# Fox attention, probabilities times values: high and low probabilities of a block pass the high values in one matmul, and the two halves are added on VectorE

**Profile.** The page is one execution under the profiler, slowest core; times in us unless marked ns, Lnnn a source line. Parts: engine busy times, 40 slices in busy tenths (PEclk is TensorE's granted clock), DMA queues, the critical chain, the costliest instruction groups (busy, mean ns, idle before and its releaser), DMA issues. The chain is left out here.

```text
span 532.6 us, 10287 instructions; the slowest of 8 cores (521.4 to 532.6 us)
## 1 busy us (share of the span) xinstructions
PE 503.5 (95%) x4043; PEld 482.6 (91%) x4043; DVE 350.7 (66%) x684; ACT 217.5 (41%) x441; POOL 118.9 (22%) x202
## 2 busy tenths in 40 slices
PE   6998999999999999989999998999999997999981
PEld 2998999999999999989998998999999975899981
DVE  5895656465665744147798876666886875879644
ACT  4632213133322233144555554556465564666200
POOL 1041322222221413057810200121133131000103
PEclk9999999999999999989999997999999997899995
DMA  7849595959687574999999976448866898456002
GB/s 222 299 65 155 158 101 156 151 175 189 135 133 123 104 99 77 161 230 261 249 303 256 339 214 162 126 133 237 223 181 188 241 195 265 156 205 198 1 2 80
DMA packets 51596, 92.53 MB, mean 174 GB/s; under 512 B 8174, under 2 KB 34246, under 8 KB 50524
## 3 DMA queue, kind: packets, MB, share of 16 engines
q1 hardware_dynamic: 49372, 89.28, 70.0%
q0 software_dynamic: 2176, 2.60, 2.2%
HBM read 70.34 MB, written 19.72 MB: 169 GB/s over the span
## 5 line engine op out<-in xcount | busy, mean ns | idle before, releaser
L668 PE MATMUL bank<-sb_own_h_hi,sb_w_hi 128*128 128x260 f32 (+1 forms) x320 | 94.7, 296 | 0.0
L1358 DVE TENSOR_TENSOR sb_w_lo<-sb_w_raw,sb_w_hi 128x1024 fp32r<-128x1024 f32 x64 | 78.1, 1221 | 23.9 <-ACT sb_w_hi L1075 23.8
L669 PE MATMUL bank<-sb_own_h_lo,sb_w_hi 128*128 128x260 f32 (+1 forms) x320 | 93.1, 291 | 0.0
L670 PE MATMUL bank<-sb_own_h_hi,sb_w_lo 128*128 128x260 f32 (+1 forms) x320 | 93.1, 291 | 0.0
L668 PE MATMUL bank<-sb_wv_hi,sb_h_hi 128*128 128x256 f32 (+3 forms) x272 | 79.6, 293 | 2.4 <-DVE sb_h_lo L1365 2.4
L670 PE MATMUL bank<-sb_wv_hi,sb_h_lo 128*128 128x256 f32 (+3 forms) x272 | 77.9, 286 | 0.0
L669 PE MATMUL bank<-sb_wv_lo,sb_h_hi 128*128 128x256 f32 (+3 forms) x272 | 77.6, 285 | 0.0
L1075 ACT ACTIVATE sb_w_hi<-sb_w_raw 128x1024 fp32r<-128x1024 f32 x64 | 67.8, 1059 | 21.2 <-PE bank L670 15.9
L668 PE MATMUL bank<-sb_h_hi,sb_wk_hi 128*128 128x256 f32 (+1 forms) x256 | 73.0, 285 | 1.8 <-DVE sb_h_lo L1365 1.8
L669 PE MATMUL bank<-sb_h_lo,sb_wk_hi 128*128 128x256 f32 (+1 forms) x256 | 73.7, 288 | 0.0
L670 PE MATMUL bank<-sb_h_hi,sb_wk_lo 128*128 128x256 f32 (+1 forms) x256 | 73.3, 286 | 0.0
(11 more groups left out here) (268 smaller groups left out, 1181.3 us busy)
## 6 DMA issues: line engine op xcount, KB each, us to landing
sb_w_raw<-w_tiles SPq DMA_DIRECT2D x67, 512.0 KB, 8.3
sb_x<-x SPq DMA_DIRECT2D x16, 512.0 KB, 7.5
d_values_hi<-sb_v_stage_hi SPq DMA_DIRECT2D x8, 528.0 KB, 8.8
d_values_lo<-sb_v_stage_lo SPq DMA_DIRECT2D x8, 528.0 KB, 13.0
sb_values_hi<-d_values_hi SPq DMA_DIRECT2D x8, 528.0 KB, 7.4
sb_values_lo<-d_values_lo SPq DMA_DIRECT2D x8, 528.0 KB, 8.9
sb_k_main<-d_keys_hi SPq DMA_DIRECT2D x8, 512.0 KB
sb_k_cross<-d_keys_lo SPq DMA_DIRECT2D x8, 512.0 KB, 8.5
```

The lines of the kernel that those rows point to most:

```text
L668: pe.matmul(out, w[0], x[0], start=first, stop=False)
L669: pe.matmul(out, w[0], x[1], start=False, stop=False)
L670: return pe.matmul(out, w[1], x[0], start=False, stop=last)
L1358: dve.tensor_tensor(lo, raw_of(n)[0][:, :, :], hi.bitcast(F32), ALU.subtract).then_inc(w_lo, 1)
```

**Timings so far.**

| what | before |
|---|---|
| time, median of 3 runs | 530.26 us (530.11 to 533.22) |
| the profiled execution's own time | 534.42 us |
| its span, slowest core (core 6) | 532.6 us |
| spans of the 8 cores | 521.4 to 532.6 us |
| mean granted TensorE clock, by core | 0.968 to 0.983 |
| TensorE matmul busy | 503.5 us (95%) |
| TensorE weight load busy | 482.6 us (91%) |
| VectorE busy | 350.7 us (66%) |
| ScalarE busy | 217.5 us (41%) |
| GpSimd busy | 118.9 us (22%) |

**Task.**

```python
def _fox_attention(q, k, v, cq, ck, q_offset):
    ...
    logits = jnp.einsum('bqhd,bkhd->bhqk', qblk, k) * scale
    logits = logits + cblk.swapaxes(1, 2)[..., None] - ck_t[:, :, None, :]
    logits = jnp.where(mask, logits, -jnp.inf)
    probs = jax.nn.softmax(logits, axis=-1)
    return jnp.einsum('bhqk,bkhd->bqhd', probs.astype(v.dtype), v)
```

**Change tried.** The high and the low probabilities of a unit lie side by side in one buffer. One matmul takes both through the high values, n queries each, and writes high x high to the first 256 columns of the head's bank and high x low to the second 256; a second matmul takes the high probabilities through the low values into the first half. Each block thus has two matmuls, of 2n and n columns, where it had three of n. ScalarE copies the first half out, and VectorE adds the second half to the copy, one group later in program order; what waited for the copy waits for the sum.

```diff
--- before.py
+++ after.py
@@ -323,8 +323,8 @@
     probs_at = at
 
     p32 = [sb(f"probs{i}", [P, GW], s_at + 4 * GW * i) for i in range(2)]
-    ph = [later(f"probs_hi{i}", [P, GW], F32R) for i in range(3)]
-    pl = [later(f"probs_lo{i}", [P, GW], F32R) for i in range(3)]
+    pair = [later(f"probs_pair{i}", [P, 2, GW], F32R) for i in range(3)]
+    ph, pl = ([of[:, x, :] for of in pair] for x in range(2))
     km_at = at
     km = [later(f"k_main{i}", [HR, SEQ], F32R) for i in range(3)]
     ks_at = at
@@ -438,6 +438,7 @@
     k_copied = sem("k_copied")
     q_rows = [sem(f"q_rows{i}") for i in range(2)]
     qk_done, p_hi, exp_done, p_lo, pv_done = (sem(s) for s in ("qk_done", "p_hi", "exp_done", "p_lo", "pv_done"))
+    o_half = sem("o_half")
     o_copied, sums_out, rcb_in, osh_in = (
         sem("o_copied"), [sem(f"sums_out{i}") for i in range(2)], [sem(f"rcb_in{i}") for i in range(2)], sem("osh_in"))
     inverted, o_even, gated_rcp, y_step, yb_hi, yb_lo = sem("inverted"), sem("o_even"), sem("gated_rcp"), sem("y_step"), sem("yb_hi"), sem("yb_lo")
@@ -916,9 +917,13 @@
                     pe.wait_ge(o_copied, h - 1)
             pe.wait_ge(p_lo, u + 1)
             o = o_bank[h % 2]
+            both = o[0:HV, :].rearrange("p (x q) -> p x q", x=2)
             for j, q0, at, n in group_layout(g):
-                p = [x[u % 3][:, at:at + n] for x in (ph, pl)]
-                last = three(pe, o[0:HV, q0:OWN], [vv[i][h % 2][:, j, :] for i in range(2)], p, j == 0, j == NB - 1)
+
+                pe.matmul(both[:, :, q0:OWN], vv[0][h % 2][:, j, :], pair[u % 3][:, :, at:at + n], start=(j == 0), stop=False,
+                          skip_group_check=True)
+                last = pe.matmul(both[:, 0, q0:OWN], vv[1][h % 2][:, j, :], pair[u % 3][:, 0, at:at + n], start=False,
+                                 stop=(j == NB - 1), skip_group_check=True)
             last.then_inc(pv_done, 1)
 
         for u in range(UNITS + 2):
@@ -1243,7 +1248,7 @@
                     act.wait_ge(osh_in, 16 * (h // 2))
                 else:
                     act.wait_ge(o_even, h // 2)
-            act.activation(oh[h % 2][:, :], o_bank[h % 2][0:HD + 1, 0:OWN], ACT.Copy).then_inc(o_copied, 1)
+            act.activation(oh[h % 2][:, :], o_bank[h % 2][0:HD + 1, 0:OWN], ACT.Copy).then_inc(o_half, 1)
 
         def high_yb(pr):
             act.wait_ge(y_step, pr + 1)
@@ -1613,6 +1618,12 @@
             dve.tensor_tensor(pl[u % 3][:, 0:w], p32[u % 2][:, 0:w], ph[u % 3][:, 0:w].bitcast(F32), ALU.subtract)\
                .then_inc(p_lo, 1)
 
+        def join_o(h):
+
+            dve.wait_ge(o_half, h + 1)
+            dve.tensor_tensor(oh[h % 2][:, :], o_bank[h % 2][0:HD + 1, OWN:2 * OWN], oh[h % 2][:, :], ALU.add)\
+               .then_inc(o_copied, 1)
+
         def invert_sums(pr):
             b = pr % 2
             dve.wait_ge(rcb_in[b], 32 * (pr // 2 + 1))
@@ -1649,6 +1660,8 @@
                 invert_sums((h - 3) // 2)
             if g == 2 and h >= 3 and h % 2:
                 heads_out((h - 3) // 2)
+            if h and g == (5 if h % 2 else 3):
+                join_o(h - 1)
             if g == 0 and h >= 4 and h % 2 == 0:
                 low_yb((h - 4) // 2)
 
@@ -1729,6 +1742,7 @@
 
         gate_last(0)
         sample_heads()
+        join_o(H - 1)
         gate_last(1)
         sample_gate()
         last_heads()
```

**Effect.** Change in run time: +0.45%.

| what | before | after |
|---|---|---|
| time, median of 20 runs each, side by side | 531.8 us | 534.42 us |
| ratio after to before, 95% interval | | 1.0045, 1.0026 to 1.0065 |
| spans of the 8 cores in the profiled execution | 521.4 to 532.6 us | 525.4 to 532.5 us |
| mean of those spans | 526.8 us | 528.5 us |

A forecast was written before the change was run, and what follows sets the result against it. TensorE's own instruction stream was taken to set the pace in attention. Saved matmul time, later query-row move and last addition: -3.0 + 1.6 + 0.45 = about -1 us, giving 529.3 us, between 525.5 and 533.5.

The forecast's parts named there:

- The matmul stream: Attention on TensorE: one of three weight loads per block of keys goes, saving 0.37 us a head, 3.0 us for eight.
- The size of the delay: Handover on GpSimd: VectorE's addition ends about 0.45 us after 437.5, stores need 1.3 us, head 7's move starts 1.6 us later.
- Where the delay acts: Before head 7: the later signal delays only the move of its query rows, where TensorE waited 3.81 us; 1.6 us more.
- The half clock stays: After TensorE's wait for head 7's query rows: the half clock, 0.50 in one stretch, stays as before.
- The last addition: At the end of attention: head 7's addition on VectorE stands before TensorE's next products and adds 0.45 us.
- The strongest way to the other side: Heads 3 and 5 begin to wait for query rows, each bringing half clock; 537 us; slower by over 1%: 0.09.

**Why the prediction was wrong.**

**The main cause of the measured outcome.** The change puts the signal that a head's output is ready behind an addition on VectorE, and this signal starts a chain on GpSimd. With the matmuls of the change and with VectorE's additions for heads 0 to 6 left in as dead work, but with the signal given by ScalarE's copy, the kernel took 0.9967 of the time before; with the signal given by the addition it takes 1.0045. These 0.8%, about 4 us, are the price of the late handover, apart from 0.1 to 0.2 us for head 7's own addition. The old matmuls with such a handover took 1.0086. The shorter matmul stream gives back 0.3 to 0.4%: without the addition and its signal the new matmuls took 0.9966. The forecast was a gain of about 1 us, counted from 530.26 us for the kernel before; 20 runs gave 531.8 us for that kernel, so 1.5 us of the distance to the measured time are not of the change.

**The matmul stream, right for a head, too large in the sum.** The prediction took the spacing of starts for the cost of a matmul, found the weight load to hold the pace below some 130 columns, and came to 0.37 us a head. A head in which TensorE never waits went from 17.31 to 16.94 us. The Trainium skill, "TensorE: Matmul & The Clock Gate", section "LDWEIGHTS (loading the stationary operand)", puts a weight load at its columns divided by 1.2, in ns; for 66 columns that is an estimate of 55 ns. The trace agrees in the spacing, with 0.055 us between the starts of matmuls over 96 columns, while it shows each of these loads as lasting 0.14 us. What the prediction did not see is that a gain in the stream is kept only where the stream sets the pace to the end: in the kernel without the addition the first six heads together took 1.9 us less than before, the stretch from head 6 to head 7 took 16.2 us instead of 15.8, and the last head, where VectorE sets the pace, took 15.3 us instead of 15.5 on the cores without half clock in it. The whole fell by 0.34% (1.8 us), where 3.0 us had been put in.

**The size of the delay, the term that was too small.** The prediction let VectorE make the addition one group later, right behind the low part of the probabilities, and had the move of head 7's query rows start 1.6 us later. Two engines in a row, each in its own order, made it more: against the next head's first logits, the store of the sums starts 4.2 us later than before for head 4 and 5.5 us later for head 5, and the move for head 7 3.8 us later.

**Where the delay acts, the step that failed.** It was put on one wait only, that for the query rows. That wait shrank, from 1.8 us to 0.4 us in the mean of the cores. The delay acted ahead of it: GpSimd's key copy for head 7 stands in GpSimd's order behind the spreading of head 4's sums, came 3.0 us later in the mean against the first logits of head 6 (on core 2 it started 4.0 us later), and fell on a later subtraction of VectorE, on core 2 one that took 2.11 us instead of 0.42. Before, the copy also held up a subtraction, one of low probabilities over 64 columns (1.1 to 2.4 us on the eight cores instead of 0.21), and TensorE waited 0.6 to 0.7 us for the maxima behind it. TensorE's waits for the maxima went from 2.0 to 4.2 us in the mean of the cores, and half clock followed between the first logits of heads 6 and 7: 4.3 us instead of 0.1. This stretch took 17.4 us instead of 15.8, and with the addition as dead work 16.1.

**"The half clock stays", wrong, and the largest amount against the kernel before.** The half clock stretch moved. Before, it lay more in the last head (5.2 us in the mean), where VectorE sets the pace and half a clock costs little. After, 1.5 us of it lay there; TensorE waited for VectorE's low parts (3.0 us in the mean, against 1.4), and fell to half clock at the start of the output projections, where it is the bottleneck: 11.7 us of half clock behind the last product with the values instead of 5.0, and 74.2 us to the end instead of 71.0. With matmuls that nobody reads put into the idle time of the last head, the same kernel took 0.9973 of the time before, with 2.1 us of half clock there and 69.8 us to the end. The same matmuls were not tried in the kernel before. The Trainium skill, "TensorE: Matmul & The Clock Gate", section "What's actually happening", says that a gate sets the clock by how busy TensorE has been and knows two levels, 1.2 and 2.4 GHz; the traces agree, with 0.50 and 1.00 granted and, on core 2, TensorE idle for 3.3 of 10 us before the fall.

The part of the late signal in this is smaller than one execution of each suggests: with the additions as dead work and the early signal the traced execution had 9.0 us of half clock behind the attention and 73.2 us to the end. Over all runs, with the time at half clock worked out from each core's granted clock and span, a core had 25.7 us with the early signal, 24.7 and 25.6 in two series of the kernel before, 29.5 in the changed kernel, 29.1 with the old matmuls and the late signal, and 19.2 with the unread matmuls. So the late signal brings some 3.8 us of half clock in the whole run. By stage, from one execution each, its price lies for about two thirds in the attention (139.3 us from the first logits of head 0 to the last product, against 137.2 with the early signal) and for one third behind it (74.2 us against 73.2).

**The last addition, too large.** 0.45 us was put in for head 7's addition, ahead of TensorE's next products. On the three cores without half clock there, the stretch from the last product with the values to the end was 68.7 us before, and with the addition and the filling matmuls 68.8 to 68.9 us. So head 7's addition costs 0.1 to 0.2 us.

**The strongest way to the other side** was named as new waits for the query rows of heads 3 and 5, with stretches at half clock behind each. In the changed kernel neither query-row wait came. Half clock as the carrier of a loss was right, its place was not.

**Open.** The signal as late as in the change but with no work of VectorE was not run: with it late by about half the kernel took 0.9978 (0.9953 to 1.0003). With the key copy put ahead of the spreading of the sums the changed kernel took 1.0031 (1.0012 to 1.0049), so the share of the collision alone is not settled; TensorE then waited 2.2 to 4.0 us for the query rows of head 7 instead, where it had waited 1.0 to 3.8 us before any change. What the unread matmuls would have gained in the kernel before is not known. And where the half clock falls differs between cores of one execution, so the sums per stage, each from one execution, are less sure than the ratios and the means over all runs.

**What to carry to other kernels.**

When a signal moves from one engine's instruction to another's, follow everything that waits for it, and everything that stands behind those waits in the order of the waiting engine; the delay is the distance to the place in the new engine's order, here 4.2 to 5.5 us, and not the 0.4 us of the operation. Where the added result is not needed by those who only wait, leave the old signal with the old instruction. And before counting a saving on TensorE, look at who sets the pace in the last stage that it reaches: idle time there can be paid for a second time, at half clock, in the stage behind.

**What the runs showed of the hardware that was not expected.**

A VectorE subtraction with both operands in SBUF is held up while GpSimd's key copy (64 x 2048 values, 1.9 us) runs: 2.11 us instead of 0.42 in the changed kernel, and 1.82 us instead of 0.21 for 64 columns in the kernel before. The Trainium skill, "SBUF — State Buffer", section "Who interferes with whom", says that a VectorE instruction with two SBUF inputs contends with a GpSimd instruction that reads SBUF, and that the shared ports are an exclusive lock. The trace agrees: the copy ran from 426.48 to 428.49 us, the subtraction began at 426.65 and ended at 428.76.

Matmuls whose results nobody reads, 18 of 512 columns in the last head (an estimate of some 4 us, from 0.22 us between the starts of two such matmuls), made the changed kernel faster by 0.7% (0.9973 against 1.0045).
